# One pass over all 2176 token columns in five blocks, a phase-split depthwise convolution and a Gram-matrix norm in a two-layer decoder step

## The chip, the cores and the metric

The kernel runs on all 8 cores of one Trainium2 chip. Each core takes one prompt sequence of 2048 tokens and 16 of the 128 sample sequences of 8 tokens, so 2176 token columns, and the cores exchange nothing. The metric is the device time of the slowest core in microseconds (us). In the profile PE is TensorE, PEld its weight load, DVE is VectorE, ACT is ScalarE, POOL is GpSimd and SP is SyncE, which here only issues DMAs.

## The reference, cut to what matters

Two layers. Each has a half-step feed-forward (SwiGLU, hidden width 2816), a token mixer, a second half-step and a gated per-layer embedding. Layer 0 mixes with a multi-scale pool and a depthwise convolution of width 31; layer 1 with a short gated convolution of width 3.

```python
x = x + 0.5 * swiglu(rmsnorm(x, norm_ffn[i, 0]), w_ffn_gate_up[i, 0], w_ffn_down[i, 0])
h = rmsnorm(x, norm_mix[i])
# even: proj = h @ w_in; pooled (windows 2,4,8,16) @ pool_proj * pool_scale
#       u = va * sigmoid(ga); conv = depthwise(u, width 31) + dw_bias
#       yb = silu(layernorm(conv));  mix = concat([pa, yb]) @ w_out
# odd:  mix = (gb * depthwise(gc * xv, width 3)) @ w_out
x = x + mix
x = x + 0.5 * swiglu(rmsnorm(x, norm_ffn[i, 1]), w_ffn_gate_up[i, 1], w_ffn_down[i, 1])
gate = sigmoid(rmsnorm(x, norm_ple[i]) @ w_ple_gate[i])
emb = rmsnorm(p[i] @ w_ple_proj[i], norm_ple_proj[i])      # p: width 256 -> 1024
x = x + gate * emb
```

The final `y` is one more rmsnorm of `x`. The last rows of the pool input, the convolution input and the short convolution input are outputs too.

## The kernel before

Everything is feature-major: a tile holds 128 features on the partitions and tokens along the free dimension. A matmul takes a 128x128 weight tile and a block of token columns, and accumulates in one of eight PSUM banks. I call one 128x128 weight tile run over all columns of a walk a pass. There are 2944 passes: 2112 for the four feed-forwards, 296 for the even mixer (96 in-projection, 4 pool projection, 124 convolution, 8 layer norm sums, 64 out-projection), 256 for the odd mixer, 160 for the embeddings, 48 for the embedding norms and 72 for the sums of squares of the nine norms. Six column blocks times 2944 passes are the 17664 matmuls of the page.

The tokens go through both layers in two groups, each a whole walk with its own load of all weights (`W.reset()`, line 992): first 1152 columns in blocks of 512, 512 and 128 (the last is the sample tokens), then 1024 in blocks of 512, 384 and 128. Weights stream as float32 from HBM into a ring of 6 bf16 slots (`RING`, `WStream`, POOL's DMA queue, line 476). Only the columns of one group fit at a time into `X` (float32 residual) and `H` (bf16 normalised input or squares).

Within a stage the order is the order in which the code is written; every engine runs its own list in order, and `Sched.op` adds the waits. `x_block_final` runs the norm of a block when its residual is final: eight ACT squares into `H`, then steps in `pending`: eight matmuls with `ONES` that sum the squares over the features, Ln and Exp on ACT, and eight DVE multiplies. `tick()` takes two such steps after each matmul group, `flush()` all of them. In the first group ACT's list has the squares of all three blocks ahead of the first Ln, so the first norm waits for the last block of `X` to land.

A feed-forward runs its 22 hidden tiles in two parts of 11: gate and up (`ffn`, 16 passes per tile), then the down-projection, which adds to `X` by a DVE `scalar_tensor_tensor` for each output tile and block. The even mixer writes the gated input to `UXP`, makes 124 diagonal 128x128 matrices `DIAG` (31 taps by 4 channel tiles) and convolves with 31 accumulating matmuls per tile and block. Block by block it then takes the layer norm sums, normalises and applies Silu. `ple` has the embedding matmuls, the gate, and the sum into `X` on POOL. For the embedding norm the first down-projection of the second feed-forward computes the whole 1024-wide embedding once more (`emb_stats_mm`, 16 passes), squares it on ACT and sums it (`emb_stats_fin`, 8 passes). At the start of `ple` DVE multiplies the embedding weights by a gain row that SP has just loaded.

## Time and profile before

| | |
|---|---|
| median of 3 runs | 2985.5 us (2985.42 to 2987.16) |
| the profiled execution | 2986.43 us |
| its span, slowest core | 2984.9 us (cores: 2967.9 to 2984.9) |
| PE busy | 2778.1 us, 93% |
| DVE, ACT, POOL busy | 36%, 28%, 9% |
| mean granted TensorE clock | 0.971 of full speed |
| DMA moved | 204.33 MB, 68 GB/s on average |

Busy time is time in which at least one instruction of the engine runs. A granted clock of 1.00 is 2.4 GHz and 0.50 is 1.2 GHz, so a stretch at 0.75 spent half of its time at the lower level. The span is the time from the first to the last instruction of the core that the profile shows.

### The profile page before, as it was taken

The numbers are of one execution on the slowest core, as the hardware profiler recorded it, in microseconds if no ns is written. First come the engines' busy times: TensorE is split into PE (matmuls) and PEld (weight loads), VectorE is DVE, ScalarE is ACT, GpSimd is POOL, SyncE is SP. The second block draws the span as 40 slices with busy tenths as digits, with TensorE's granted clock in tenths as the row PEclk, the third lists the DMA queues.
The fourth block names the chain that finished last, engine by engine and source line by source line (L and its number), as shares of the span: only waits on it lengthen the run. The fifth ranks groups of instructions, "written<-read, shape, count | busy, mean of one in ns | idle before, by whom it ended". The sixth has DMA issues, their size and how long they took to land.

```text
span 2984.9 us, 42479 instructions; the slowest of 8 cores (2967.9 to 2984.9 us)
## 1 busy us (share of the span) xinstructions
PE 2778.1 (93%) x17664; PEld 1497.3 (50%) x17664; DVE 1086.6 (36%) x2309; ACT 837.6 (28%) x1671; POOL 263.9 (9%) x407
## 2 busy tenths in 40 slices
PE   2999998999889999999984999989998999999996
PEld 1554444555445555455442555555554555555553
DVE  2432454222532247522253223542225222762234
ACT  2102344222430122322143112452224202232124
POOL 0000000000220000000021000000003100000003
PEclk8999999999999999999997999999999999999998
DMA  6433411524143525153416542405341634525332
GB/s 145 82 57 61 64 30 29 89 50 78 25 72 53 96 44 86 36 89 51 77 46 148 89 75 45 73 14 97 57 78 26 110 65 74 89 46 89 64 64 75
DMA packets 62497, 204.33 MB, mean 68 GB/s; under 512 B 8288, under 2 KB 15072, under 8 KB 62304
## 3 DMA queue, kind: packets, MB, share of 16 engines
q0 software_dynamic: 44592, 179.16, 35.3%
q1 hardware_dynamic: 17712, 22.45, 2.7%
q8 instruction: 139, 2.28, 0.3%
q14 instruction: 54, 0.44, 0.1%
HBM read 371.06 MB, written 10.62 MB: 128 GB/s over the span
## 4 chain that ended last, share of the span: by engine, by line
PE 86%; DVE 4%; ACT 4%; DMA 4%; issue 1%; SPq 1%; POOL 0%; DVEq 0%; POOLq 0%; ACTq 0%
PE ps L466 86%; ACT h L421 2%; DVE h L434 2%; DMA x<-xT 2%; DMA ring<-wts 2%; DVE x L434 1%; SPq L476 1%; ACT scr L421 1%; ACT L421 0%; DVE scr L434 0%; DVE v L430 0%; ACT nrs L421 0%; DVE x L430 0%; DVE ring L430 0%; POOL x L447 0%
## 5 line engine op out<-in xcount | busy, mean ns | idle before, releaser
L466 PE MATMUL ps<-h,ring 128*128 128x512 bf16 (+2 forms) x11352 | 1790.9, 320 | 43.2 <-DVE h L434 24.2
L466 PEld LDWEIGHTS ps<-h,ring 128*128 128x128 bf16 x11352 | 963.3, 99 | 853.5 <-issue 53.5
L421 ACT ACTIVATE scr<-ps 128x512 f32<-128x512 f32 (+2 forms) x858 | 396.3, 472 | 1636.2 <-PE ps L466 1580.6
L466 PE MATMUL ps<-hid,ring 128*128 128x512 bf16 (+2 forms) x4224 | 656.7, 317 | 2.6 <-ACT esq L421 1.9
L430 DVE TENSOR_TENSOR hid<-ps,scr 128x512 bf16<-128x512 f32 (+2 forms) x528 | 282.6, 535 | 968.0 <-PE ps L466 957.3
L466 PEld LDWEIGHTS ps<-hid,ring 128*128 128x128 bf16 x4224 | 356.3, 98 | 301.9 <-ACT esq L421 2.8
L476 POOL DMA_DIRECT2D ring<-wts x298 | 157.9, 534 | 2498.1 <-PE ps L466 2463.7
L434 DVE SCALAR_TENSOR_TENSOR x<-ps,x 128x512 f32<-128x512 f32 (+2 forms) x384 | 202.0, 533 | 384.5 <-PE ps L466 381.4
L421 ACT ACTIVATE h<-x 128x512 bf16<-128x512 f32 (+2 forms) x432 | 199.0, 499 | 397.8 <-DVE x L434 237.4
L434 DVE SCALAR_TENSOR_TENSOR h<-x,par,nrs 128x512 bf16<-128x512 f32 (+2 forms) x384 | 214.0, 605 | 162.1 <-ACT nrs L421 154.6
L466 PE MATMUL ps<-h,ones 128*128 128x512 bf16 (+2 forms) x432 | 98.4, 384 | 118.8 <-ACT h L421 118.1
L466 PEld LDWEIGHTS ps<-h,ones 128*128 128x128 bf16 x432 | 41.4, 113 | 168.2 <-ACT h L421 111.3
L421 ACT ACT_TABLE_LOAD x87 | 111.6, 1283 | 29.9 <-PE ps L466 27.5
L447 POOL TENSOR_TENSOR x<-x,scr 128x512 f32<-128x512 f32 (+2 forms) x96 | 101.0, 1062 | 158.6 <-DVE scr L434 158.5
L466 PE MATMUL ps<-pt,ring 128*128 128x512 bf16 (+2 forms) x384 | 81.4, 331 | 30.3 <-DVE ring L430 19.7
L466 PE MATMUL ps<-uxp,diag 128*128 128x512 bf16 (+2 forms) x620 | 108.4, 336 | 0.0
L434 DVE SCALAR_TENSOR_TENSOR scr<-scr,ps 128x512 f32<-128x512 f32 (+2 forms) x96 | 49.5, 526 | 93.5 <-ACT scr L421 87.5
L466 PEld LDWEIGHTS ps<-uxp,diag 128*128 128x128 bf16 x620 | 55.1, 97 | 52.3
L466 PEld LDWEIGHTS ps<-pt,ring 128*128 128x128 bf16 x384 | 34.5, 102 | 62.0 <-DVE ring L430 20.4
L466 PE MATMUL ps<-ycat,ring 128*128 128x512 bf16 (+2 forms) x384 | 60.0, 317 | 0.0
L430 DVE TENSOR_TENSOR x<-ps,x 128x512 f32<-128x512 f32 (+2 forms) x96 | 49.0, 528 | 28.3 <-PE ps L466 28.3
L434 DVE SCALAR_TENSOR_TENSOR scr<-scr,par,scr 128x512 f32<-128x512 f32 (+2 forms) x96 | 57.2, 596 | 3.4
(61 smaller groups left out, 510.8 us busy)
## 6 DMA issues: line engine op xcount, KB each, us to landing
ring<-wts POOLq DMA_DIRECT2D x216, 512.0 KB, 8.1
ring<-wts POOLq DMA_DIRECT2D x80, 768.0 KB, 6.9
x<-xT SPq DMA_DIRECT2D x32, 256.0 KB, 6.7
yT<-x SPq DMA_DIRECT2D x24, 256.0 KB, 2.1
scr<-gpprow SPq DMA_DIRECT2D x8, 256.0 KB, 5.3
yT<-x SPq DMA_DIRECT2D x8, 192.0 KB, 1.9
pt<-pT POOLq DMA_DIRECT2D x4, 288.0 KB, 23.1
pt<-pT POOLq DMA_DIRECT2D x4, 256.0 KB, 12.0
```

The lines of the kernel that those rows point to most:

```text
L421: S.op("act", lambda e: e.activation(out=out, in_=in_, func=func, **kw), reads=rd, writes=[out])
L430: S.op("dve", lambda e: e.tensor_tensor(out=out, in0=in0, in1=in1, op=op), reads=[in0, in1], writes=[out])
L434: S.op("dve", lambda e: e.scalar_tensor_tensor(out=out, in0=in0, scalar=scalar, in1=in1, op0=op0, op1=op1), reads=rd, writes=[out])
L447: S.op("pool", lambda e: e.tensor_tensor(out=out, in0=in0, in1=in1, op=op), reads=[in0, in1], writes=[out])
L466: ins = e.matmul(ps_ap, l, r, start=(i == 0), stop=(i == n - 1))
L476: S.op(eng, lambda e: e.dma_start(out=out, in_=in_), reads=[in_], writes=[out], dma_sem=sem, dma_total=total, extra_deps=extra)
```

## The change

Seven things change, all in one rewrite.

1. **One walk.** `X`, `H` and the rest hold all 2176 columns; blocks are 512, 512, 512, 512 and 128 (the samples last). Every weight is loaded once. The ring becomes one space of 16384 columns in which `WStream.fill` places tiles of any width as soon as there is room.
2. **Three parts** of 8, 7 and 7 hidden tiles instead of two of 11, so that `HID` fits. The down-projection adds to `X` three times.
3. **Norm steps** wait for a modelled PE time (`pend`, `delay`) and for the block that is needed next (`ensure`), and squares go out one by one behind each residual tile.
4. **Start.** `params` is loaded ahead of `X`; only block 0 is squared and normed ahead of the first weight matmul, on ACT and DVE in turn; the weight queue waits for its last piece. The squares of blocks 1 to 4 are on POOL. Six weight tiles run over a block before the next block.
5. **Convolution.** The input `u` is written by phase (token mod 8), stored to HBM (`u_pm`) and read back with 16 channels x 8 phases on the partitions (`uc`). For each of 32 channel groups, five matmuls of 272 or 256 columns and four of 16 (sample tokens) replace the 31 taps; their weight matrices are made on DVE. The layer norm sums accumulate over the groups in two banks. Normalised rows return through HBM (`yb_pm`) while the pool half of the out-projection runs; the other half follows.
6. **Gram matrix.** The embedding norm is p' (W W') p: W W' (256x256) is made once per layer by 16 matmuls of 256 columns, and each block needs 4 + 2 matmuls instead of 16 + 8.
7. In the odd mixer one DVE multiply moves to ACT and one ACT copy is gone; the gain row is folded in during the last down-projection.

```diff
-GCOLS = [1024 + NS * TS, 1024]
-HPARTS = [list(range(0, 11)), list(range(11, 22))]
+BLOCKS = [(0, 512), (512, 512), (1024, 512), (1536, 512), (2048, 128)]
+HPARTS = [list(range(0, 8)), list(range(8, 15)), list(range(15, 22))]
+RINGC = 16384
+EVEN_ORDER = [("vg", 0), ("xa", 3), ("vg", 1), ("xa", 2), ("vg", 2), ("xa", 1), ("vg", 3), ("xa", 0)]
...
+    def lead_order(nt, lead=2):
+        out = [(t, b) for t in range(lead) for b in range(NB - 1)]
+        out += [(t, NB - 1) for t in range(lead)]
+        return out + [(t, b) for t in range(lead, nt) for b in range(NB)]
+
+    dma("sp", PAR[:, :], d_par[:, :], "psem")
+    for c in range(8):
+        x0_tk = dma("sp", X[:, c, 0:512], d_xT[:, c, 0:512], f"x0_{c}")
+    W.gate = (x0_tk,)
...
+    push_norm(0, "norm_ffn00", H, delay=0.0)
+    for b in range(1, NB):
+        c0, n = BLOCKS[b]
+        dma_group("sp", [(X[:, c, c0:c0 + n], d_xT[:, c, c0:c0 + n]) for c in range(8)], f"xsem{b}",
+                  extra=(W.tk[("gu", 0, 0, 3)],) if b == 1 else ())
+    for b in range(1, NB):
+        c0, n = BLOCKS[b]
+        for c in range(8):
+            tt("pool", H[:, c, c0:c0 + n], X[:, c, c0:c0 + n], X[:, c, c0:c0 + n], ALU.mult)
...
+                if first and pi == 0 and t == 2 and b + 1 < NB:
+                    push_norm(b + 1, next_first, H, delay=0.0)
...
+            else:
+                s0 = c0 // 8
+                dst = US[j][:, :, s0:s0 + 64].rearrange("p q s -> p s q")
+                i0 = th[:, 0:n].rearrange("p (s q) -> p s q", q=8)
+                i1 = vh[:, 0:n].rearrange("p (s q) -> p s q", q=8)
+            dve_stt(dst, i0, 1.0, i1, ALU.add, ALU.mult)
...
+            while ppq and (force or ppq[0][0] <= pet[0] or len(ppq) >= NPB):
...
+        def conv(cg):
+            w = cw_ap(cg)
+            pb = bank()
+            S.label = "even_conv"
+            items = [(pb[:, 0:ROWC], w[:, 4, :], UC[:, cg, 4:4 + ROWC], True, False)]
+            for d in range(4):
+                items.append((pb[:, 0:NSTEP], w[:, d, :], UC[:, cg, d:d + NSTEP], False, False))
+                o_ = 4 + ROWC + NS * d
+                items.append((pb[:, NSTEP:ROWC], w[:, d, :], UC[:, cg, o_:o_ + NS], False, d == 3))
+            mm_multi(items, [w[:, :, :], UC[:, cg, :]], [pb[:, 0:ROWC]])
+            act(V[:, cg, :], pb[:, 0:ROWC], AF.Identity, bias=pcol("dw_bias", cg))
...
+        def ln_mul(j):
+            dve_tt(vj(j), vj(j), rsb, ALU.mult)
+            for g in range(8 * j, 8 * j + 8):
+                act(YST[j % 2][:, g - 8 * j, :], V[:, g, :], AF.Silu, bias=pcol("ln_bias", g), scale=pcol("ln_gain", g))
+            tk = dma("sp", ysv[:, 8 * j:8 * j + 8, :], YST[j % 2][:, :, :], f"yst{j}")
+            dma("sp", YS[:, j, :, :], d_yb[j * 128:(j + 1) * 128, :, :], f"ys{j}", extra=(tk,))
...
+            a = X[:, mo, c0:c0 + n_]
+            return a.rearrange("p (q s) -> p q s", q=8) if b == SB else a.rearrange("p (s q) -> p q s", q=8)
...
+        pre = [(mo, b) for b in range(NB - 1) for mo in range(8)]
+        hooks = {4: lambda: (ln_sub(0, "dve"), ln_sub(1, "pool"), ln_sub(3, "pool"), ln_mul(0)),
+                 8: lambda: ln_mul(1),
+                 12: lambda: (ln_sub(2, "dve"), ln_mul(2)),
+                 16: lambda: ln_mul(3)}
```

**The start, on PE.** `h,ones` are the sums of squares of a block, `h,ring` the first weight matmuls. Before:

```order
L466 MATMUL ps<-h,ones 128x512 x16
L466 MATMUL ps<-h,ring 128x512 x16
L466 MATMUL ps<-h,ones 128x128 x8
L466 MATMUL ps<-h,ring 128x512 x112
L466 MATMUL ps<-h,ring 128x128 x64
```

Of the change:

```order
L492 MATMUL ps<-h,ones 128x512 x8
L492 MATMUL ps<-h,ring 128x512 x48
L492 MATMUL ps<-h,ones 128x512 x8
L492 MATMUL ps<-h,ring 128x512 x96
L492 MATMUL ps<-h,ones 128x512 x8
L492 MATMUL ps<-h,ring 128x512 x96
```

The sums of block 1 now stand behind three weight tiles (48 matmuls) of block 0, not ahead of all weight matmuls.

**The convolution, on PE.** `uxp,diag` and `uxs,diag` are the taps before, `vb,ones` and `vsq,ones` the layer norm sums, `pb` the pool output on its way into the pool projection. Before, from the end of the in-projection:

```order
L466 MATMUL ps<-uxp,diag 128x512 x124
L466 MATMUL ps<-vb,ones 128x512 x4
L466 MATMUL ps<-vsq,ones 128x512 x4
L466 MATMUL ps<-uxp,diag 128x512 x124
L466 MATMUL ps<-h,ring 128x512 x4
L466 MATMUL ps<-vb,ones 128x512 x4
L466 MATMUL ps<-vsq,ones 128x512 x4
L466 MATMUL ps<-uxs,diag 128x128 x124
```

Of the change, the same place (of the nine rows of a channel group the first three):

```order
L492 MATMUL ps<-pb_71,ring 128x512
L492 MATMUL ps<-h,ring 128x128 x8
L492 MATMUL ps<-pb_72,ring 128x512
L492 MATMUL ps<-uc,ring 128x272
L492 MATMUL ps<-uc,ring 128x256
L492 MATMUL ps<-uc,ring 128x16
```

The first convolution matmul now reads `uc`, which a DMA fills, directly behind the last in-projection; no other PE work stands between.

**The same place, on SP's queue.** `us` is the phase-ordered input, `yst` the normalised rows. Before there is nothing of the convolution:

```order
L476 DMA o_dw_s<-st_dw 512x352
L476 DMA o_dw_s<-o_ds 512x1x128
L476 DMA o_pool_s<-o_ps 512x1x128
L476 DMA scr_71<-gpprow 128x512
L476 DMA scr_72<-gpprow 128x512
```

Of the change:

```order
L508 DMA u_pm<-us_58 128x2176
L508 DMA scr_79<-st_pool 128x240
L508 DMA o_pool_s<-scr_79 128x128
L508 DMA uc<-u_pm 128x8x272 x4
L508 DMA o_dw_p<-o_dp 512x1x30
L508 DMA o_pool_p<-ptail 512x1x15
L508 DMA yb_pm<-yst_52 128x8x272
L508 DMA ys<-yb_pm 128x2176
L508 DMA yb_pm<-yst_53 128x8x272
L508 DMA ys<-yb_pm 128x2176
```

All four reads of `uc` stand behind `o_pool_s<-scr_79`, the last sample columns of the in-projection; each `ys` stands behind the landing of its own `yb_pm`, and the next `yb_pm` behind that `ys`.

## Rows read from the trace of the kernel before

**Rows 1.** The page, part 1: busy us (share of the span) xinstructions

```profile
span 2984.9 us, 42479 instructions; the slowest of 8 cores (2967.9 to 2984.9 us)
...
PE 2778.1 (93%) x17664; PEld 1497.3 (50%) x17664; DVE 1086.6 (36%) x2309; ACT 837.6 (28%) x1671; POOL 263.9 (9%) x407
```

**Rows 2.** Timeline of PE: start us, us, work (first form named), count

```profile
190.82 85.96 PE L466 MATMUL ps<-h,ring 128*128 128x512 bf16 x528
276.62 21.53 PE L466 MATMUL ps<-hid,ring 128*128 128x512 bf16 x99
...
504.63 82.51 PE L466 MATMUL ps<-h,ring 128*128 128x512 bf16 x512
586.98 3.18 PE L466 MATMUL ps<-hid,ring 128*128 128x512 bf16 x14
...
1743.10 76.58 PE L466 MATMUL ps<-h,ring 128*128 128x512 bf16 x528
1819.51 10.74 PE L466 MATMUL ps<-hid,ring 128*128 128x512 bf16 x49
```

**Rows 3.** Windows: start:end us, busy time per engine, granted clock, DMA share, GB/s

```profile
0.00:59.51 59.51, 6.82 (x17) 2.12 (x18) 5.99 (x12) 13.17 (x29) 5.65 (x14) 0.83 0.87 182
452.72:504.63 51.91, 44.07 (x232) 21.30 (x233) 25.09 (x50) 21.10 (x43) 1.59 (x3) 0.90 0.15 24
775.70:843.92 68.22, 51.30 (x265) 24.90 (x265) 34.79 (x61) 33.12 (x60) 25.89 (x23) 0.86 0.15 28
1517.70:1626.76 109.06, 57.92 (x297) 28.08 (x297) 42.87 (x77) 47.03 (x97) 33.01 (x36) 0.75 0.54 128
2256.20:2314.88 58.68, 44.79 (x264) 24.51 (x265) 30.63 (x59) 31.90 (x62) 23.57 (x23) 0.88 0.18 32
2913.30:2984.90 71.60, 46.79 (x273) 25.01 (x272) 33.89 (x70) 34.90 (x69) 25.02 (x26) 0.81 0.26 78
```

**Rows 4.** Timeline of the start, on ACT, PE and DVE [idle before <-releaser]

```profile
12.88 4.26 ACT L421 ACTIVATE h<-x 128x512 bf16<-128x512 f32 x8 [10.54 <-DMA x<-xT]
...
17.29 3.57 PE L466 MATMUL ps<-h,ones 128*128 128x512 bf16 x8 [17.29 <-ACT h L421]
...
51.09 1.70 ACT L421 ACTIVATE h<-x 128x128 bf16<-128x128 f32 x8 [17.62 <-DMA x<-xT]
...
53.97 5.39 DVE L434 SCALAR_TENSOR_TENSOR h<-x,par,nrs 128x512 bf16<-128x512 f32 x8 [39.83 <-ACT nrs L421]
...
59.51 5.61 PE L466 MATMUL ps<-h,ring 128*128 128x512 bf16 x16 [22.74 <-DVE h L434]
```

**Rows 5.** Groups by form: xcount | busy us, mean ns | idle before, releasers

```profile
L434 DVE SCALAR_TENSOR_TENSOR h<-x,par,nrs 128x512 bf16<-128x512 f32 x192 | 141.7, 774 | 125.3 <-ACT nrs L421 118.0 <-PE ps L466 7.3
L434 DVE SCALAR_TENSOR_TENSOR x<-ps,x 128x512 f32<-128x512 f32 x192 | 132.7, 691 | 332.3 <-PE ps L466 332.3
L447 POOL TENSOR_TENSOR x<-x,scr 128x512 f32<-128x512 f32 x48 | 63.4, 1329 | 88.7 <-DVE scr L434 88.7
L421 ACT ACT_TABLE_LOAD x87 | 111.6, 1283 | 29.9 <-PE ps L466 27.5 <-PEq L311 1.1
L421 ACT ACTIVATE h<-v,par 128x512 bf16<-128x512 f32 x12 | 9.7, 815 | 3.1 <-DVE v L430 3.1
L430 DVE TENSOR_TENSOR scr<-scr 128x526 f32<-128x526 f32 x12 | 8.4, 698 | 0.0
```

**Rows 6.** DMA: queues (packets, MB, share of 16 engines); issues (KB, us to landing)

```profile
q0 software_dynamic: 44592, 179.16, 35.3%
q1 hardware_dynamic: 17712, 22.45, 2.7%
...
uxs<-st_dw POOLq DMA_DIRECT2D x1, 480.0 KB, 8.6
...
o_pool_s<-o_ps SPq DMA_DIRECT2D x1, 256.0 KB, 2.7
```

More of the change, by code:

```diff
@@ L88, in pack_weights @@
 def pack_weights(inp):
-    tiles = weight_tile_list()
+    tiles = [t for t in weight_tile_list() if t[0][0] != "cw"]
     tot = sum(n for _, n in tiles)
@@ L509, in get @@
-        def get(self, key, ahead):
-            idx = self.order.index(key)
-            while self.pos <= idx:
-                assert self.free, ("no free weight slot for", key)
-                self._load_next()
-            while self.pos < len(self.order) and self.pos <= idx + ahead and self.free:
-                self._load_next()
-            return self.loaded[key]
+            self.head = 0
+            self.live = {}
+            self.nd = 0
+            self.last = {}
+            self.tk = {}
@@ L580, in s_stats, with _run, ensure, tick @@
+    def _run(st):
+        lab = S.label
+        st[2]()
+        S.label = lab
+    def ensure(b):
+        while any(st[0] <= b for st in pend):
+            _run(pend.pop(0))
+    def tick(k=2):
+        for _ in range(k):
+            if not pend or pend[0][1] > pet[0]:
+                return
+            _run(pend.pop(0))
+    def push_norm(b, gname, SQ, delay=2.0):
+        c0, n = BLOCKS[b]
+        final = gname == "norm_final"
+        box = []
+        def stats():
             S.label = "norm_" + gname
@@ new lines, in even_mixer @@
+        for oi, (t, b) in enumerate(order):
+            ensure(b)
+            kind, j = EVEN_ORDER[t]
+            S.label = "even_" + kind
+            if kind == "vg":
+                vg_item(j, b)
+            else:
+                pool_item(j, b)
+            tick(3)
+            pp_run()
+            if oi >= 10 and built[0] < CWN:
+                build_cw("dve")
+            if last[t] == oi:
+                W.done((kind, j))
+                if kind == "vg":
+                    tk = dma("sp", d_u[j * 128:(j + 1) * 128, :, :], US[j][:, :, :], f"us{j}")
+                    us_tk[j] = tk
@@ L1016, in build_program @@
-    out_sems = ["osem_a", "osem_b"] + sorted(n_ for n_ in S.sem_names if n_.startswith("ysem") or n_.startswith("yo"))
+                tt("pool", X[:, mo, c0:c0 + n], X[:, mo, c0:c0 + n], t1[:, 0:n], ALU.add)
+                sqq.append(mo)
+                if len(sqq) > 1:
+                    square(HID, sqq.pop(0), b)
+                if b == NB - 1:
+                    W.done(("pleg", l, mo))
+                tick()
+            while sqq:
+                square(HID, sqq.pop(0), b)
+            push_norm(b, next_g, HID, delay=3.0)
```

1004 lines of the change are left out of this document (483 added, 521 removed).

## The prediction

> **What bounds the kernel now.** I read the page first: PE is busy 2778.1 us of a span of 2984.9, every other engine far less [rows 1]. So PE sets the time, and the question is what PE does in that time. Busy time alone doesn't say it, because a matmul at the lower clock counts as busy for twice as long. I therefore took the price of a matmul from three stretches without a gap [rows 2]. The 528 matmuls of eleven gate/up tiles take 276.62 - 190.82 = 85.80 us (352 of 512 columns, 176 of 128). The same stretch of a later feed-forward with 16 of the 512-column ones already done takes 586.98 - 504.63 = 82.35. So 512 columns cost 3.45 / 16 = 0.2156 us, and 128 columns (85.80 - 352 x 0.2156) / 176 = 0.0563. In the second group 76.41 us hold 176 each of 512, 384 and 128, which gives 0.162 for 384.
>
> One pass of a weight tile over all columns then costs 3 x 0.2156 + 0.162 + 2 x 0.0563 = 0.9216 us, and 2944 passes 2713 us. The rest of the span, 272 us, is waiting and lower clock. The windows show where [rows 3]. The start takes 59.5. `ple` is four windows: their 88 passes (80, and 8 of norm sums) need 42.9 us in the first group and 38.2 in the second, so 25, 66 (with the change of group), 20 and 33 us (with the end) are lost. The out-projection after the convolution loses 17 in the first group: 72 passes of 0.4875 are 35.1 of its 51.9. These six are 221 of the 272; the granted clock there is 0.75 to 0.90. The feed-forwards run at full speed.
>
> **Part 1, PE's work.** The change takes away 124 convolution passes and 48 of the embedding norm; the 8 layer norm passes change shape. 2764 passes stay. A pass is now 4 x 0.2156 + 0.0563 = 0.9187 us, so 2539.3 us.
>
> To it come the new shapes. On the line between 128 and 384 columns, 256 cost 0.109 and 272 cost 0.116. The trace has no matmul of 16 columns. The same line goes down to 0.010; against that each has a weight load of its own, and the smallest matmul with one, of 128 columns, takes 0.056. I take 0.056 (128 of them are 7.2 us; the ends are 1.3 and, at twice the row, 14). The convolution is 32 x (0.116 + 4 x 0.109 + 4 x 0.056) = 24.8 us, the layer norm sums 64 x 0.116 = 7.4, the Gram matrices 32 x 0.109 = 3.5, and the six passes per layer with them 12 x 0.9187 = 11.0. Together PE has 2586 us of work, 127 less than before: about 90 from the convolution, 30 from the embedding norm, 8 from the block shape.
>
> **Part 2, the start.** Now PE's first weight matmul begins at 59.5, since DVE's first scaling waits 39.8 us for Ln and Exp, which stand on ACT behind the squares of the last block [rows 4]. Block 0 itself is there at 12.9. With the change its chain is 13.5 (params go first), sums of 3.6 from the same rows to about 17.5, Ln and Exp 1.2 (52.8, the end of the last squares, to 53.97), scaling 5.4: PE begins at about 25. But the sums of block 1 stand behind three tiles of block 0, 24 x 2 x 0.2156 = 10.3 us, so at 35.5. The weight queue carries 179.16 MB in 35.3% of the span, 170 GB/s, so a 0.52 MB tile takes 3.1 us; SP's carries 22.45 MB in 2.7%, 278 GB/s, so a block of X (2.1 MB) takes 7.5 [rows 6]. Block 1 is let go behind the fourth weight tile (13.5 + 2 + 12.4 = 28) and shares the engines with four more, so it lands at about 43. Its eight squares on POOL at 1.33 us, the row of POOL's other two-operand work [rows 5], end at 54. PE waits 18.5 there. Later blocks land ahead of their turn. With about 3 us of lower clock the start costs 46 us, where 59.5 were: half of the early begin is given back. The ends: 28 if nothing waits, 60 if block 1 comes last of all.
>
> **Part 3, the even mixer.** In-projection: a pool item of window 16 costs DVE 4 adds and one more of 0.70 [rows 5] and two small copies, about 3.8 us, against 1.95 of PE. PE may be three items ahead before it must wait for a pool result. That costs about 5.5 us for window 16, 6 for window 8 (with the eight weight builds, 640 columns each, about 0.85 by the 0.698 of 526 columns), 1 for window 4: 12 us. Before the convolution PE has nothing to do while `uc` comes back: SP gets to it when the last sample columns are evicted (0.6), two issues (1.6), and 0.56 MB in rows of 544 B. The nearest row is 256 KB in rows of 512 B, 2.7 us [rows 6], so 5 to 6; the sample part comes on POOL's queue, where 480 KB took 8.6. I take 9, and 2 for the clock after it.
>
> Convolution: per group PE has 0.776 + 0.232 = 1.01 us, DVE a weight build of 0.85 and every second time a square, about 1.05, POOL a copy of 272 columns of 0.7 (half of 1.33). Loss 6. Behind it DVE has about 1.9 of statistics, ACT 3.6 of Ln, Exp and two table loads of 1.28 [rows 5], then four times a scaling by the inverse deviation and eight Silus of 272 columns, 0.6 each, between half and all of the 0.815 of 512 [rows 5], a write and a read of HBM. DVE carries six operations of 2176 columns (2.3 each) and 32 evictions of 0.69, and with the waits between them 38 us, where PE has 27.6 of first halves. Then the second halves have 0.86 us of PE per item and DVE 0.69 + 0.70 of the next norm: 41 us against 31. Loss 20 in all.
>
> **Part 4, the rest.** In the last third of a feed-forward DVE has an eviction and a scaling per 7 matmuls: 1.465 by the rows [rows 5] against 1.51. It just fits, so I cost the third addition to X at nothing; its 56 passes are 51 us of PE, so a slip of 10% would be 5 us, 20 for the four. The ends of stages lose less than now, because the last block is 128 columns and isn't needed until two tiles of four blocks (27 us) are done: 4 each at the two embedding feed-forwards, 2 to 3 each at the other two and the odd mixer, 5 for the first `ple`. The gain row, DVE's product with it and the change of group go. The last `ple` and the end keep 17 of 33: two final norms are still behind each other at the end.
>
> Sum of losses: 46 + 12 + 11 + 6 + 20 + 8 + 7 + 5 + 17 = 132. Span 2586 + 132 = 2718. The profiled execution took 2986.43 for a span of 2984.9, so 1.5 more; it is within 1 us of the median 2985.5. I predict 2719.
>
> **A row and a rule.** Evictions into X in the out-projection, which now step over 32 bytes, and the 16 phase-ordered writes, which step over 544, I took at the contiguous 0.69 [rows 5]. No operation of the trace steps like this. The slow end is POOL's row, 1.33 for the same shape; the fast end is 0.69, since a stepped access moves no less. I take 0.69, the row of the same engine. At 1.33, 32 evictions add 20 us ahead of the fourth Silu's return and 32 more add 20 behind it, and the phase writes a few that PE's surplus hides: 42 together.
>
> The Trainium skill, Advanced Engine Details and Errata, section Memory Cachelines, says that SBUF is read in 16-byte lines and that an access pattern which finds a different line each time pays a penalty. By that rule both patterns are slow; it gives no price, and no run here shows it. It is the first rival below.
>
> **The rivals.** *Stepped accesses on DVE cost double:* 2719 + 42 = 2761. For it: X is read and written at a step of eight elements, 64 times. Against it: no row shows any such cost. *The waits come back:* PE's work falls by 127 but the 272 us stay, as starts and ends turn into the pool, HBM and statistics waits of the one long even mixer: 2586 + 272 + 1.5 = 2860. For it: `uc`, `yst` and DVE queues stand in a row with nothing else for PE. Against it: 144 us of the old loss is `ple` and its changes, which have 5 blocks to overlap now. *The two trips through HBM make it slower:* conv and layer norm wait for four reads, and four write-read pairs stand behind each other on SP. At p us per transfer that is 4p against 34 us of convolution, and 8p against the 38 us of first halves; 12p = 72 + 267 is where the whole gain is gone, p = 28 us, ten times the 2.7 us row, though `uc` has only about twice the bytes. With p = 30 it is about 3007. *The change doesn't do what it says* can only touch single parts: if the 16-column matmuls cost 0.11, it is 7 us.
>
> **How the numbers follow.** The forecast 0.66, with 2670 to 2755 by the ends of the start, of the gap (6 to 20) and of the last thirds. Stepped accesses 0.17, waits come back 0.09, HBM trips 0.02, and 0.06 that it is even below 2670, since almost all estimates of waits could be hidden by a bank or two. From 2660 to 2815 leaves out under 0.2. A measurement can tell 0.2%, 6 us, from no change. All but the HBM rival are far below: faster 0.97, same 0.01, slower 0.02.
>
> **What would show it.** PE: about 2600 us of work; first weight matmul near 25, then one wait on POOL's squares of 15 to 20 us; a gap of about 10 us between the last `h,ring` of the in-projection and the first `uc`; group spacing near 1.05 us in the convolution. DVE: `x<-ps,x` with 8x64 columns at 0.69 or nearer 1.33 decides the first rival. A `ple` without a wait at its start and at a clock near 1. It is wrong if the feed-forwards lose their full clock, if 256-column matmuls don't lie on the line, or if the weight stream, half as dense, still makes PE wait.

## The result, and the profile after

The changed kernel takes 0.9496 [0.9468, 0.9523] of the time before: 2835.5 us where 2985.5 were, 150 us less, and 116 us more than the 2719 forecast. In some executions several cores show a lower granted clock for a time (two of the four runs, so that the median of all is 2944.8); those are left out here and in the experiments, e13_xcontig has one run without it, and e6_ensure, whose best run (2826 us) shows it on cores 2, 3, 6 and 7 (2818 to 2825 us), is read from its other cores.

The page's first part, span and PE (busy us, share, instructions); it answers [rows 1]:

```profile
span 2834.2 us, 34662 instructions; the slowest of 8 cores (2819.0 to 2834.2 us)
PE 2644.0 (93%) x14264; PEld 1283.1 (45%) x14264; DVE 1182.1 (42%) x1978; ACT 735.9 (26%) x1255; POOL 279.1 (10%) x396
```

PE's share is 93% as before, so this row doesn't show where the forecast failed. The stages do. Windows of the slowest core: start; in-projection with the gap; convolution; out-projection; one feed-forward; first `ple`; last `ple` and end (busy us and instructions per engine, granted clock, DMA share, GB/s). They answer [rows 3]:

```profile
0.00:181.06 181.06, 132.84 (x681) 62.26 (x682) 56.26 (x103) 42.14 (x64) 41.00 (x55) 0.92 0.48 100
556.16:698.31 142.15, 100.29 (x509) 46.47 (x507) 97.15 (x168) 70.22 (x87) 10.95 (x18) 0.87 0.44 79
698.31:732.30 33.99, 31.86 (x354) 26.28 (x354) 20.79 (x41) 25.21 (x51) 18.69 (x34) 0.91 0.13 10
732.30:847.77 115.47, 83.01 (x353) 34.75 (x354) 101.48 (x106) 46.11 (x81) 9.96 (x3) 0.82 0.18 48
847.77:1347.83 500.06, 500.06 (x2729) 243.84 (x2727) 174.93 (x298) 99.75 (x178) 29.75 (x56) 1.00 0.24 41
1347.83:1462.60 114.77, 91.10 (x442) 42.23 (x440) 57.12 (x88) 60.05 (x100) 44.70 (x41) 0.90 0.07 13
2708.50:2834.20 125.70, 91.86 (x452) 43.21 (x449) 59.89 (x98) 63.52 (x108) 44.49 (x40) 0.86 0.20 73
```

A stage's loss is its length less its matmuls at full-rate prices [rows 2]; in the convolution a channel group counts as the 0.89 us at which the groups follow each other. The first `ple` has 88 passes of 0.9187 us, 80.8, so of 114.77 it loses 34. The same for all stages, and its spread over the cores 0, 1, 3, 5, 6 and 7, whose matmul records are complete:

| stage | loss forecast | loss after, slowest core | six cores |
|---|---|---|---|
| start | 46 | 56 | 51 to 56 |
| in-projection and gap | 12 + 11 | 50 | 40 to 50 |
| convolution | 6 | 5 | 4 to 5 |
| layer norm and out-projection | 20 | 50 | 49 to 50 |
| first `ple` | 5 | 34 | 33 to 34 |
| last `ple` and end | 17 | 44 | 44 |
| four feed-forwards, odd mixer | 8 + 7 | 12 | 12 to 16 |
| sum | 132 | 251 | |

2834.2 - 251 leaves 2583 us of matmul work, where 2586 were forecast. This figure is counted with the prediction's own prices, so by itself it tests only the counts and the convolution; the feed-forward window tests the prices. There PE is busy for all of 500.06 us at a clock of 1.00, and by the prices its matmuls need 499.7. PE's work is right; the waits are 119 us too low.

Costs of single operations, grouped by line and shape (count | busy, mean ns | idle before), answering [rows 5]:

```profile
L455 ACT ACTIVATE pa<-ps,par 128x512 bf16<-128x512 f32 x16 | 39.4, 2463 | 3.3 <-PE ps L492 3.3
L471 DVE SCALAR_TENSOR_TENSOR us<-scr,scr 128x512 bf16<-128x512 f32 x16 | 37.5, 2345 | 11.7 <-ACT scr L455 11.7
L464 DVE TENSOR_TENSOR x<-ps,x 128x512 f32<-128x512 f32 x96 | 87.3, 951 | 14.6 <-PE ps L492 14.5
L464 DVE TENSOR_TENSOR v<-v,scr 128x2176 f32<-128x2176 f32 x6 | 15.2, 2531 | 0.1
L464 POOL TENSOR_TENSOR v<-v,scr 128x2176 f32<-128x2176 f32 x2 | 9.7, 4887 | 0.0
L476 DVE TENSOR_SCALAR scr<-scr 128x272 f32<-128x272 f32 x1 | 4.2, 4225 | 0.0
L492 PE MATMUL ps<-pb,ring 128*128 128x512 bf16 x16 | 7.0, 440 | 17.4 <-DVE pb L464 7.9 <-DVE pb L471 6.0 <-DVE scr L480 3.4
```

The writes that step over 544 bytes cost 2.35 us on DVE and 2.46 on ACT, where I took 0.69. Of the 96 evictions into X, 64 step over 32 bytes; with 0.69 for the other 32 they come to (87.3 - 22.1) / 64 = 1.02.

PE's timeline at the start with POOL's squares of block 1 (start, length, instructions merged, in brackets the idle time before and what ended it), answering [rows 4]; and the gap before the convolution with POOL's and SP's DMA issues there:

```profile
17.91 3.57 PE L492 MATMUL ps<-h,ones 128*128 128x512 bf16 x8 [17.91 <-DVE cmaskb L480]
28.35 12.26 PE L492 MATMUL ps<-h,ring 128*128 128x512 bf16 x48 [6.87 <-DVE h L471]
53.47 8.01 POOL L464 TENSOR_TENSOR h<-x 128x512 bf16<-128x512 f32 x8 [32.13 <-DMA x<-xT]
61.53 3.59 PE L492 MATMUL ps<-h,ones 128*128 128x512 bf16 x8 [20.92 <-POOL h L464]
698.31 4.92 PE L492 MATMUL ps<-uc,ring 128*128 128x272 bf16 x36 [24.23 <-DMA uc<-st_dwc]
```

```profile
677.37 12.31 SPq L508 DMA_DIRECT2D uc<-u_pm  x4
690.25 0.90 POOL L508 DMA_DIRECT2D uc<-st_dwc  x1 [16.03 <-DMA uc<-u_pm]
696.49 0.87 POOL L508 DMA_DIRECT2D uc<-st_dwc  x1 [1.83 <-DMA uc<-u_pm]
```

POOL's loads of the sample states each wait for the read of `uc`, though they write other columns: `Sched.region` takes the span from the first to the last byte of an access, and the two interleave in one tensor.

`ple`, and the out-projection on PE and then DVE:

```profile
1363.82 1.89 PE L492 MATMUL ps<-h,ring 128*128 128x512 bf16 x8
1372.95 3.60 PE L492 MATMUL ps<-hid,ones 128*128 128x512 bf16 x8 [7.24 <-ACT hid L455]
748.13 5.58 PE L492 MATMUL ps<-pa,ring 128*128 128x512 bf16 x16 [5.08 <-DVE x L464]
780.97 12.25 PE L492 MATMUL ps<-ys,ring 128*128 128x512 bf16 x44 [3.50 <-DVE x L464]
809.75 3.59 PE L492 MATMUL ps<-h,ones 128*128 128x512 bf16 x8 [7.75 <-ACT h L455]
813.14 7.29 PE L492 MATMUL ps<-ys,ring 128*128 128x512 bf16 x32
```

```profile
733.36 4.22 DVE L476 TENSOR_SCALAR scr<-scr 128x272 f32<-128x272 f32 x1
768.32 27.07 DVE L464 TENSOR_TENSOR x<-ps,x 128x512 f32<-128x512 f32 x27
798.74 0.75 DVE L471 SCALAR_TENSOR_TENSOR h<-x,par,nrs 128x512 bf16<-128x512 f32 x1 [3.35 <-ACT nrs L455]
814.80 0.75 DVE L471 SCALAR_TENSOR_TENSOR h<-x,par,nrs 128x512 bf16<-128x512 f32 x1 [2.80 <-ACT nrs L455]
```

The eight matmuls behind such a wait take 3.6 us, where the eight of `h,ring` take 1.89. In the out-projection DVE has no idle time from 733 to 795 us. Then a block takes it 814.80 - 798.74 = 16.1 us, of which 2.8 are idle, while PE needs 8.6.

### The profile page after: what moved, and what is told of

Read it like the earlier page. It is cut to its first block, busy times and chain, and to the rows that moved or that the text cites. A ratio compares the mean times of both kernels' runs of the same rounds, so it can differ in the third digit from the quotient of the medians.

```text
span 2834.2 us, 34662 instructions; the slowest of 8 cores (2819.0 to 2834.2 us)
## 1 busy us (share of the span) xinstructions
PE 2644.0 (93%) x14264; PEld 1283.1 (45%) x14264; DVE 1182.1 (42%) x1978; ACT 735.9 (26%) x1255; POOL 279.1 (10%) x396
## 4 chain that ended last, share of the span: by engine, by line
PE 84%; DVE 8%; DMA 3%; ACT 2%; POOL 1%; issue 1%; SPq 0%; DVEq 0%; POOLq 0%; ACTq 0%
PE ps L492 84%; DVE h L471 2%; DVE x L464 2%; DMA x<-xT 1%; DVE scr L464 1%; POOL x L464 1%; ACT scr L455 1%; DVE us L471 1%; DVE scr L471 1%; DVE x L471 1%; DVE v L464 1%; ACT L455 0%; DMA ring<-wts 0%; DMA uc<-u_pm 0%; DMA scr<-st_sc 0%
## 5 line engine op out<-in xcount | busy, mean ns | idle before, releaser
L492 PE MATMUL ps<-h,ring 128*128 128x512 bf16 (+1 forms) x9120 | 1711.9, 349 | 16.2 <-DVE h L471 9.4
L492 PEld LDWEIGHTS ps<-h,ring 128*128 128x128 bf16 x9120 | 823.4, 99 | 887.5 <-issue 26.6
L455 ACT ACTIVATE scr<-ps 128x512 f32<-128x512 f32 (+1 forms) x665 | 353.0, 536 | 1553.7 <-PE ps L492 1528.8
L464 DVE TENSOR_TENSOR hid<-ps,scr 128x512 bf16<-128x512 f32 (+1 forms) x440 | 269.0, 611 | 990.3 <-PE ps L492 984.3
L492 PE MATMUL ps<-hid,ring 128*128 128x512 bf16 (+1 forms) x3520 | 653.5, 347 | 0.0
L471 DVE SCALAR_TENSOR_TENSOR x<-ps,x 128x512 f32<-128x512 f32 (+1 forms) x480 | 282.1, 607 | 261.8 <-PE ps L492 261.2
L471 DVE SCALAR_TENSOR_TENSOR h<-x,par,nrs 128x512 bf16<-128x512 f32 (+1 forms) x320 | 215.2, 714 | 134.7 <-ACT nrs L455 131.9
L455 ACT ACTIVATE h<-x 128x512 bf16<-128x512 f32 (+1 forms) x244 | 134.2, 565 | 224.7 <-DVE x L471 127.6
L492 PE MATMUL ps<-h,ones 128*128 128x512 bf16 (+1 forms) x280 | 65.7, 383 | 58.9 <-POOL h L464 20.9
L464 POOL TENSOR_TENSOR x<-x,scr 128x512 f32<-128x512 f32 (+1 forms) x80 | 88.9, 1123 | 143.9 <-DVE scr L471 143.3
L464 DVE TENSOR_TENSOR x<-ps,x 128x512 f32<-128x512 f32 (+1 forms) x112 | 91.3, 855 | 15.1 <-PE ps L492 14.9
## 6 DMA issues: line engine op xcount, KB each, us to landing
uc<-u_pm SPq DMA_DIRECT2D x4, 544.0 KB, 14.1
```

The source lines that it names most:

```text
L455: S.op("act", lambda e: e.activation(out=out, in_=in_, func=func, **kw), reads=rd, writes=[out])
L464: S.op(eng, lambda e: e.tensor_tensor(out=out, in0=in0, in1=in1, op=op), reads=[in0, in1], writes=[out])
L471: S.op("dve", lambda e: e.scalar_tensor_tensor(out=out, in0=in0, scalar=scalar, in1=in1, op0=op0, op1=op1), reads=rd, writes=[out])
L492: ins = e.matmul(ps_ap, l, r, start=st, stop=sp)
```

## The experiments

Each is the changed kernel with one edit unless it says otherwise; "after" is the changed kernel. Losses are taken as above, and a spread is over the cores with complete records.

### The norm sums in `ple`

**e1_delay**

```diff
-            push_norm(b, next_g, HID, delay=3.0)
+            push_norm(b, next_g, HID, delay=10.0 if b < NB - 2 else 3.0)
```

> Only change to the changed kernel: in `ple` the norm sums of blocks 0 to 2 come 10 us of matmul work behind the block, not 3. Theory (they stand too early in PE's list, ahead of squares that tanh, DVE, POOL and ACT deliver one after the other; PE idles, then runs at half clock): the waits of `hid,ones` on ACT of 3.5 to 7.2 us go for three of the five blocks of each `ple`, the loss of the first `ple` falls from 34 us to about 12 and that of the second from 44 to about 27, so 2835 becomes about 2796. Rival (the chain of DVE, POOL and ACT in `ple` is itself longer than PE's 2.16 us per tile, so the wait only moves to the next block's H): within 10 us of 2835.

Measured: 2838, 2841 and 2865 us, ratio 0.9543 [0.949, 0.9596], and the sums stand where they stood:

```profile
1359.27 1.89 PE L492 MATMUL ps<-h,ring 128*128 128x512 bf16 x8
1368.42 3.19 PE L492 MATMUL ps<-hid,ones 128*128 128x512 bf16 x8 [7.26 <-ACT hid L455]
```

The delay alone has no effect, so my theory fell in this form. Something else runs the step: the next block begins with `ensure(b)`, which runs every queued step of blocks up to b, the next norm's too.

**e6_ensure** and **e15_ensure3**

```diff
-    def ensure(b):
-        while any(st[0] <= b for st in pend):
+    def ensure(b, gname=None):
+        while any(st[0] <= b and gname in (None, st[3]) for st in pend):
...
-            ensure(b)
+            ensure(b, f"norm_ple{l}")
...
-            push_norm(b, next_g, HID, delay=3.0)
+            push_norm(b, next_g, HID, delay=10.0 if b < NB - 2 else 3.0)
```

(e15_ensure3 has the first two edits and keeps 3.0.)

> In `ple`, `ensure(b)` at the start of a block runs every queued norm step of blocks up to b, and so the sums of the next norm that the block before has just queued, whatever their delay. Only change to the changed kernel: in `ple` it runs only the steps of the norm that `ple` itself reads, and the delay of the next norm's sums is 10 us. Theory (this call, not the delay, puts the sums at the block's end): the waits of `hid,ones` on ACT go in three of the five blocks of each `ple`, the first `ple` loses about 12 us where it lost 34, the second about 27 where it lost 44, and 2835 becomes about 2796. Rival (the chain of DVE, POOL and ACT is itself the bound): the same idle time stands elsewhere in `ple` and the time is within 8 us of 2835.

> The `ensure` edit alone, with the old delay of 3 us. Theory (`ensure` forced the sums to the block's end, 3 us of PE work earlier than the delay asked; the chain of tanh, DVE, POOL and ACT is 7 us behind PE): with 3 us the wait of `hid,ones` shrinks from 3.5 to 7 us to under 4 but does not go, `ple` loses about 25 us in place of 34, about 2820. Rival (the delay alone would have done): 2835 as before. Second rival (3 us are enough): as the run with both, about 2800.

Measured, e6_ensure: cores 0, 1, 4 and 5 take 2794.8, 2787.7, 2800.0 and 2793.0 us, where after they took 2827.0, 2819.0, 2833.0 and 2830.7: 31 to 38 less. In two further runs cores 0 to 3 take 2788 to 2799. The first `ple` loses 15 us where it lost 34, the last 30 where it lost 44. e15_ensure3: 2814.5, ratio 0.9419 [0.9405, 0.9433], losses 21 and 34. The first rows are e6_ensure, the last e15_ensure3, core 0 of each:

```profile
1368.60 1.89 PE L492 MATMUL ps<-hid,ones 128*128 128x512 bf16 x8
1390.04 1.89 PE L492 MATMUL ps<-hid,ones 128*128 128x512 bf16 x8
```

```profile
1365.97 3.57 PE L492 MATMUL ps<-hid,ones 128*128 128x512 bf16 x8 [3.02 <-ACT hid L455]
```

The call placed the sums, as expected, and with it mended the delay matters: 3 us leave a wait of 3.02 and the lower clock, 10 us leave neither. Of the 33 us of both stages, the call alone gives (34 - 21) + (44 - 34) = 23, the delay 10 more.

### The convolution's input

**e2_uc**

```diff
-UCC = 4 + NSTEP + NS + 4 * NS
+UCC = 4 + NSTEP + NS
...
+    UCS = alloc("ucs", [128, CG, 4 * NS], BF16, at=z1 + CG * UCC * 2)
...
+        dma("pool", UCS[:, :, :], d_stdc[:, :, :], "ud")
...
                     us_tk[j] = tk
+                    if j == 3:
+                        load_uc(2)
+                        load_uc(3)
+                elif 0 < t < 5:
+                    load_uc(t // 2)
```

`UCS` is loaded in `late_loads`, ahead of the mixer; `load_uc(j)` clears the pad columns on POOL and reads quarter j.

> Only change to the changed kernel: the sample states of the convolution get a tensor of their own, loaded ahead of the even mixer, and each quarter of `uc` is read back as soon as its `us` is written, while PE still has in-projection tiles. Theory (the gap of 24.2 us is a queue effect: four reads of 0.56 MB that share the engines, and sample states that wait for them although they touch other bytes): the gap falls to 1 to 3 us, 2835 becomes about 2812. Rival (the last trip through HBM, write 4.3 us and read back, is the gap whatever the order): the gap stays above 10 us and the time above 2823.

Measured: 2821.7 us, ratio 0.9454 [0.9433, 0.9474], 14 us less. PE's wait in front of the convolution:

```profile
672.59 0.60 PE L493 MATMUL ps<-uc,ring 128*128 128x272 bf16 x2 [2.42 <-ACT scr L456]
```

24.23 us became 2.42, and no DMA ends it any more: the gap was the order of the queues and the false dependency, which this run doesn't part. The in-projection with the gap loses 26 to 29 us where it lost 40 to 50, 18 less on average. But the convolution loses 6 to 12 where it lost 4 to 5 (on the slowest core its first layer norm sums wait 4.6 us for DVE), so some 14 of the 22 us reach the end.

### Stepped accesses

**e3_qmajor**

```diff
-                dst = US[j][:, :, s0:s0 + 64].rearrange("p q s -> p s q")
-                i0 = th[:, 0:n].rearrange("p (s q) -> p s q", q=8)
+                dst = US[j][:, :, s0:s0 + 64]
+                i0 = th[:, 0:n].rearrange("p (s q) -> p q s", q=8)
...
-                    dst = PA[:, c, :, s0:s0 + 64].rearrange("p q s -> p s q")
+                    dst = PA[:, c, :, s0:s0 + 64]
```

> Only change to the changed kernel: the phase-ordered writes of `us` and `pa` run in the order of the destination (64 contiguous bf16) and step over 32 bytes in the source, where they stepped over 544 bytes in the destination. Theory (a write that steps over 544 bytes is what costs 2.35 us on DVE and 2.46 on ACT; a 32-byte step costs about 1.0 as the evictions into X do): `us` falls to about 1.0 us, `pa` to about 1.1, the in-projection's loss from 26 us to about 12, and 2835 becomes about 2820. Rival (any access that finds a new line for each element costs the same, read or write): `us` and `pa` stay above 2 us and the time within 5 us of 2835.

Measured: 2824.5 us, ratio 0.9465 [0.9448, 0.9482], and

```profile
L471 DVE SCALAR_TENSOR_TENSOR us<-scr,scr 128x512 bf16<-128x512 f32 x16 | 17.4, 1089 | 24.5 <-ACT scr L455 24.5
L455 ACT ACTIVATE pa<-ps,par 128x512 bf16<-128x512 f32 x16 | 11.0, 689 | 5.4 <-PE ps L492 5.4
L492 PE MATMUL ps<-pb,ring 128*128 128x512 bf16 x14 | 5.8, 415 | 13.0 <-DVE pb L471 8.6 <-DVE scr L480 2.3 <-DVE pb L464 2.1
```

In the destination's order each DVE write takes 1.26 us less and each ACT write 1.77, 20 and 28 us in sum; `us` came out as expected, `pa` cheaper. Little of it reaches PE: its wait for pool results falls from 17.4 to 13.0 (two of the 16 records are missing), the in-projection with the gap loses 36 to 44 where it lost 40 to 50, 7 less on average, and the time falls by 11. Most of it lay beside PE's work.

**e5_pa_natural** and **e7_pe_steps**

```diff
-    PA = alloc("pa", [128, 4, 8, ROWC], BF16, at=z0)
+    PA = alloc("pa", [128, 4, TCOLS], BF16, at=z0)
...
-                    dst = PA[:, c, :, s0:s0 + 64].rearrange("p q s -> p s q")
-                    src = pq[:, 0:n].rearrange("p (s q) -> p s q", q=8)
-                act(dst, src, AF.Copy, scale=pcol("pool_scale", c))
+                act(PA[:, c, c0:c0 + n], pq[:, 0:n], AF.Copy, scale=pcol("pool_scale", c))
```

```diff
-            dve_tt(xv(mo, b), po, xv(mo, b), ALU.add)
+            xo = X[:, mo, c0:c0 + n_]
+            dve_tt(xo, pb[:, 0:n_], xo, ALU.add)
```

The first diff is e5_pa_natural; in e7_pe_steps (the second) `cols` returns `pa` and `ys` rearranged "p q s -> p s q", so PE steps and X doesn't.

> Only change to the changed kernel: `pa` stays in token order, so its 16 ACT evictions are contiguous and so are the 32 evictions into X of the first halves of the out-projection; the 32 of the second halves still step over 32 bytes. Theory (stepped evictions are what makes the out-projection lose 50 us and, by ACT, a part of the in-projection's 26): the first halves save 32 x 0.31 = 10 us and the in-projection up to 10, so 2835 becomes 2815 to 2825. Rival (the first halves wait for the statistics, the Silus and HBM, not for DVE): the out-projection's loss stays above 45 us and the time above 2828.

> Only change to the changed kernel: in the out-projection the matmuls read `pa` and `ys` in token order, stepping over 544 bytes, so PSUM and X are in token order and all 64 evictions into X are contiguous. Theory (the step costs DVE 0.31 us per eviction and DVE sets the pace there; PE reads stepped operands at its usual price): the evictions fall from 1.0 to 0.69 us, the out-projection's loss of 50 us to about 35, 2835 becomes about 2820. Rival (PE pays for the step as DVE and ACT do): a 512-column matmul takes 0.5 us or more in place of 0.2156, 256 matmuls add 70 us or more, about 2890. Second rival (the waits on ACT's squares and on HBM set the pace, not DVE): PE as before and the time within 5 us of 2835.

Measured, e5_pa_natural: 2829.5 at best, ratio 0.9504 [0.9468, 0.954], which can't be told from after; the out-projection loses 44 to 47 where it lost 49 to 50, so the rival was nearer. e7_pe_steps: 2974 us, ratio 0.9978 [0.9948, 1.0009], the out-projection loses 186. By form, and a window in it:

```profile
L492 PE MATMUL ps<-ys,ring 128*128 128x512 bf16 x128 | 118.1, 1097 | 0.0
L464 DVE TENSOR_TENSOR x<-ps,x 128x512 f32<-128x512 f32 x96 | 66.2, 690 | 168.9 <-PE ps L492 168.9
760.00:800.00 40.00, 40.00 (x45) 5.43 (x43) 16.56 (x15) 12.44 (x24) 0.00 (x0) 0.50 0.24 75
```

PE pays for the step more than DVE did (its first rival), 118.1 / 128 = 0.92 us a matmul at a granted clock of 0.50. So this run did not isolate DVE's price, and the next does.

**e13_xcontig**

```diff
-            return a.rearrange("p (q s) -> p q s", q=8) if b == SB else a.rearrange("p (s q) -> p q s", q=8)
+            return a.rearrange("p (q s) -> p q s", q=8)
```

> Only change to the changed kernel: the 64 evictions into X of the out-projection are contiguous. It leaves out the return from phase order to token order, so the tokens of the four prompt blocks come out permuted; the amount of work is the same. Theory (the step over 32 bytes costs DVE 0.3 to 0.4 us per eviction, and DVE is the bound of the out-projection from the layer norm on): evictions of 0.69 us, 64 x 0.35 = 22 us less on DVE, the stage's loss from 49 us to about 30, 2835 becomes about 2816. Rival (the layer norm's six operations of 2.5 us, POOL's port and the waits for Ln and Exp are the bound): the loss stays above 40 us and the time above 2826.

Measured: 2824.9 us, evictions of 0.69, and the out-projection loses 36 to 37 where it lost 49 to 50:

```profile
L464 DVE TENSOR_TENSOR x<-ps,x 128x512 f32<-128x512 f32 x96 | 63.3, 687 | 24.3 <-PE ps L492 24.2
```

The step is worth 13 us of the 30 by which that stage was mis-sized, between the theory and its rival. The whole falls by 11. With DVE faster PE waits 5.4 us in this stage for `ys` to come back from HBM, which it did not after.

### The rest of the out-projection

**e9_outdelay** and **e10_port**

```diff
-            push_norm(b, next_g, H)
+            push_norm(b, next_g, H, delay=6.0 if b < NB - 2 else 2.0)
```

```diff
-            tt(eng, vj(j), vj(j), mub, ALU.subtract)
+            S.op(eng, lambda e: e.tensor_tensor(out=vj(j), in0=vj(j), in1=mub, op=ALU.subtract),
+                 reads=[vj(j), mub, var[:, 0:n]], writes=[vj(j)])
```

> Only change to the changed kernel: in the out-projection the norm sums of blocks 0 to 2 come 6 us of matmul work behind the block, not 2. Theory (DVE bounds the second halves with 8 evictions of 1.0 us and 8 scalings of 0.7 per block, 13.6 us, and idles 2.7 us more at each block's end because the scalings queue up behind Ln and Exp while evictions could run): the idle time goes, the out-projection's loss falls from 49 us to about 40, 2835 becomes about 2826. Rival (PE's half clock after each wait for squares is the price, not DVE): the waits of `h,ones` on ACT go, and with the clock the loss falls to 30 or less, 2816. Second rival: within 4 us of 2835, since DVE's sum of work stays.

> Only change to the changed kernel: POOL's two subtractions of the layer norm wait until DVE has made the variance. Theory (DVE's one-input operation on 272 columns takes 4.23 us where its neighbours take 0.44, because POOL's 4.89 us subtraction beside it keeps it from the memory port the two share): it falls to about 0.45, Ln begins 3.8 us earlier, and 2835 becomes about 2831 to 2835. Rival (the 4.2 us is the operation's own price, or a wait of another kind): it stays at 4 us or more.

Measured, e9_outdelay: the out-projection loses 42 to 43, some 6 less, but the next feed-forward 2 to 4 more. Start and in-projection, which differ from run to run, lose 3 more on average, so the time is 2836 (0.9492 [0.9478, 0.9506]), which is what the second rival named. e10_port: 2844, ratio 0.9518 [0.9499, 0.9537], slower if anything. DVE, then POOL:

```profile
731.03 0.30 DVE L476 TENSOR_SCALAR scr<-scr 128x272 f32<-128x272 f32 x1
738.71 6.81 DVE L464 TENSOR_TENSOR v<-v,scr 128x2176 f32<-128x2176 f32 x1
731.49 11.75 POOL L946 TENSOR_TENSOR v<-v,scr 128x2176 f32<-128x2176 f32 x2 [1.29 <-DVE scr L476]
```

The small operation falls from 4.22 to 0.30, so POOL's subtraction had held it. But one of DVE's products over 2176 columns now takes 6.81 in place of 2.43: the blocking moved to the next operation that shares the port, and lost 4.4 us there. The Trainium skill, SBUF — State Buffer, section SBUF: two separate sides, says that a GpSimd operation holds a port pair for the whole instruction against DVE operations in a two-port mode or with two SBUF inputs. The row of the product, which has two SBUF inputs, agrees; whether the small operation, with one, runs in a two-port mode, no row shows.

### The start

**e4_gate**, **e8_start** and **e11_start2**

```diff
-                  extra=(W.tk[("gu", 0, 0, 3)],) if b == 1 else ())
+                  extra=(x0_tk,) if b == 1 else ())
```

e8_start has this too, and makes the squares of the next block behind tile 4 on ACT and DVE in turn. e11_start2:

```diff
+    W.limit = 3
     W.fill()
     W.gate = ()
+    x1_tk = dma_group("sp", [(X[:, c, 512:1024], d_xT[:, c, 512:1024]) for c in range(8)], "xsem1",
+                      extra=(W.tk[("gu", 0, 0, 1)],))
+    W.limit = len(wtiles)
+    W.gate = (x1_tk,)
+    W.fill()
+    W.gate = ()
```

> Only change to the changed kernel: the load of block 1 of X waits for block 0 of X, not for the fourth weight tile, so it shares the DMA engines with the first weights. Theory (PE's 20.9 us wait at 61.5 us is the late landing of block 1 and the eight squares on POOL behind it): block 1 lands near 30 instead of 53 us, the wait falls to under 6 us, the first weight tile comes about 4 us later, and 2835 becomes about 2822. Rival (the start is bound by bytes, weights and X together, so what block 1 gains the weights lose): the wait moves to `ring` on the weight queue and the time stays within 5 us of 2835.

> Change to the changed kernel: block 1 of X waits for block 0 only, and the squares of blocks 1 to 4 are made by ACT and DVE in turn behind the fifth tile of the block before, not by POOL. Theory (POOL's 8 x 1.0 us of squares are the second half of PE's wait for block 1): the wait at 61.5 us goes entirely, a further 3 to 6 us below the run that moves the load alone, about 2816 to 2820. Rival (bytes are the bound): no better than the run that moves the load alone.

> Change to the changed kernel: block 1 of X is loaded behind the second weight tile and ahead of the fourth, weight tiles 3 to 7 wait for it, blocks 2 to 4 wait for the seventh tile, and ACT and DVE make the squares of block 1. Theory (the start is bound by the order of the bytes: PE needs three weight tiles, then block 1, and the rest only at 3.45 us a tile): block 1 lands at 36 to 40 us, PE's wait at 61 us falls from 21 us to under 5, the start's loss from 51 to 56 us to about 35, 2835 becomes about 2816. Rival (the DMA engines reach no more than about 170 GB/s there, so tiles 3 to 7 come late): PE waits for `ring` 10 us or more and the time stays above 2828.

Measured, e4_gate: 2835.9 at best, ratio 0.955 [0.9348, 0.9752]; the wait for POOL is still 17.2 to 19.3 us, because block 1 now shares the engines with seven weight tiles and the other blocks (POOL's squares begin at 51.7 us, 53.5 after). The rival was right on the time, though the wait stays with POOL and doesn't move to `ring`. e8_start: 2853.6 at best, ratio 0.9602 [0.9433, 0.977], slower, and the start loses 70 to 74; with the squares on ACT and DVE at the end of each block, every block waits 3 to 5 us for them and 4.8 for the scaling. e11_start2: 2824.8, ratio 0.9454 [0.9435, 0.9473]:

```profile
44.48 5.31 PE L492 MATMUL ps<-h,ring 128*128 128x512 bf16 x16 [3.81 <-DMA ring<-wts]
53.07 3.57 PE L492 MATMUL ps<-h,ones 128*128 128x512 bf16 x8 [3.28 <-DVE h L464]
68.05 12.22 PE L492 MATMUL ps<-h,ring 128*128 128x512 bf16 x47 [3.24 <-DVE h L471]
```

One wait of 20.9 us became three of 3 to 4, the start's loss falls from 51 to 56 to 39 to 48. This run changes three things: the order of the loads, the engines of block 1's squares (ACT and DVE, not POOL) and the place of its sums, a tile later. What helps is above all the order of need over both queues: block 1 lands at 37.0 us on the slowest core, so by my estimate POOL's 8.01 us of squares would have ended near 45 too, ahead of the sums at 53. It gave a little over half of what I expected.

### All together

**e12_all** has e2, e3, e6, e9, e10 and e11; **e14_all2** leaves e10 out, takes `pa` from e5 and reads the last quarter of `uc` behind the last pool item:

```diff
-                    if j == 3:
-                        load_uc(2)
-                        load_uc(3)
-                elif 0 < t < 5:
+                else:
                     load_uc(t // 2)
```

> All edits that keep the computation, together: sample states apart and early reads of `uc`; `us` and `pa` written in the destination's order; `ensure` in `ple` by norm and delay 10 us; the out-projection's delay of 6 us; POOL's subtractions behind the variance; the start in the order of need. Theory (the losses are separate and add up: gap 13 to 20, phase writes 5 to 10, `ple` 33, out-projection 9, port 0 to 4, start 18): 2835 - 90 = about 2745. Rival (each wait that goes uncovers the next, above all in the in-projection, where DVE is the bound, and in the out-projection): above 2770.

> The combination again, with three differences: `pa` in token order in place of the destination's order (first halves contiguous), the last read of `uc` issued behind the sample state of the last pool item, and POOL's subtractions as in the changed kernel. Theory (SP's queue held the sample state of the last pool item back behind a read of `uc` that waited, which cost up to 7 us at the head of the convolution on some cores, and 32 contiguous evictions save 5 us): 2764 becomes 2748 to 2755. Rival (the in-projection is bound by DVE, so contiguous `pa` evictions and the other order only move its waits): within 4 us of 2764.

Measured, e12_all: 2765.5, ratio 0.9257 [0.9242, 0.9273]. e14_all2: 2756.5, ratio 0.9223 [0.921, 0.9237], 79 us below after and 229 below before; the best here. Both lie between their theory and their rival, e14_all2 2 us above its theory. In e12_all core 1's first layer norm sums waited 6.87 us (0.7 to 5.0 on the others), behind DVE, which waited 8.35 for a sample state; its load stood on SP's queue behind a read of `uc` that waited. In e14_all2 the convolution loses 2; its other losses on core 1 are 39 at the start, 22 in the in-projection, 40 in the out-projection, 16 and 31 in `ple`. So start, in-projection and convolution are at or below the forecast, and what is still missing stands in the out-projection (40 where 20 were forecast) and in `ple` and the end (47 where 22 were). Alone, e2 gave 14, e3 11, e6 about 35 and e11 11, 71 in sum against 79 here with e5, e9 and the later read besides, so the causes add up.

## Why the prediction was wrong

**Part 1 was right.** 2586 us of work forecast, 2583 found. The nine matmuls of a convolution group take 0.66 us (0.776 forecast), so the 16-column ones were nearer the low end, and a group is 0.89 us apart, not 1.01.

**Part 4, the step that failed most: "5 for the first `ple`" and "17" for the last.** They lost 34 and 44, 56 us too much in all. I argued that five blocks overlap, and did not follow `ensure(b)` inside `ple`: it empties the queue of the next norm at every block, so PE stops 3.5 to 7 us ahead of the sums of each of the first four blocks and runs at 1.2 GHz behind the stop. Of the first `ple`'s 34 us, 23.7 are idle PE (114.77 - 91.10), the rest is the lower clock. e1_delay showed that the delay alone moves nothing, e15_ensure3 that the call is 23 of the 56 us, e6_ensure that call and delay together are 33. Behind it the first `ple` still loses 15, the last one and the end 30; what of the latter is the two final norms, no run separates. This wait is rival 2's ("the waits come back"), in a place that I had named as evidence against it. Its time, 2860, was nearer to the result than mine, and the even mixer, to which it gave the waits, lost 105 us where I had 49.

**Part 3, "loss 20 in all" in the out-projection.** It was 50. Stepped evictions are 13 of the 30 missing (e13_xcontig), the sums' place 6 (e9_outdelay). The remaining 11 are open: POOL's hold on the port kept DVE some 4 us, but e10_port moved it without taking anything off PE. My count had DVE as the bound of the first halves at 38 us; they take 49 (732.3 to 780.97), with evictions of 1.02 and not 0.69 and six wide operations of 2.53 and not 2.3. I gave the second halves 41 us where four blocks of 16.1 us make 64.

**Part 3, "12" for the in-projection and "9, and 2" for the gap.** 40 to 50 where 23 were forecast. The read of `uc` was taken as one transfer of 5 to 6 us beside a sample part of 8.6; it is four that share the engines, and the sample part came behind them and not beside, by a dependency that bounding ranges invented. e2_uc gives 18 back here, 3 of which the convolution loses again. PE's waits for pool results, 17.4 against 12, are the rest that a row shows.

**Part 2, 46 at the start.** 51 to 56. The wait is the one forecast in kind and place, POOL's squares, 20.9 us where 18.5 were. That its length came out so near is partly luck: PE began at 28.35 and not at 25, POOL's squares took 8.01 us and not 10.6, and block 1 landed at 53 us and not at 43: the rates of 170 and 278 GB/s that I took for weights and X are those of each queue alone, and the page gives 200 for both in the first 71 us. e4_gate shows that letting block 1 go earlier hardly makes it land earlier, e11_start2 that another order of both queues does.

**The row and the rule.** The Trainium skill's Memory Cachelines section (Advanced Engine Details and Errata) was right against my row: both patterns, which step in SBUF, are slower. (ACT's read that steps over 32 bytes in PSUM is not: 0.69 in e3_qmajor, and 0.69 for the contiguous `pa` of e5_pa_natural.) My first rival had the mechanism; its price of 1.33 us lies between the 32-byte step, 1.02, and the 544-byte step, 2.35. By the stages the two together are about 13 + 7 us (e13_xcontig, e3_qmajor) where that rival gave 42, so the mechanism I rejected was not what the forecast missed most.

**Of the marks I named**, PE's work and the start's single wait came out (20.9 us, just above the 15 to 20); the spacing of the convolution groups (0.89 and not 1.05), the gap of 10 us and a `ple` near full clock did not, and the evictions of 1.02 lie halfway between 0.69 and 1.33. The feed-forwards kept their full clock. The rival of the two trips through HBM needed 28 us per transfer; the medians are 14.1 for a read of `uc`, 4.4 and 3.9 for `yb_pm` and `ys`.

## What to carry to other kernels

A step that is queued for later runs at the earliest of all the calls that may run it: before you cost a wait at nothing, list every call that empties the queue. Where PE's work shrinks, cost each wait that stays twice, once as idle time and once as the lower clock behind it. A layout that is read in another order than it is written puts a step on one engine; take its price from a run on that engine, since here it went from nothing (ACT reading PSUM at 32 bytes) to 1.8 us a write (ACT writing SBUF at 544).

## What the runs showed of the hardware

- 512 bf16 written at a step of 544 bytes: 2.35 us on DVE and 2.46 on ACT; in the destination's order with a 32-byte step in the source 1.09 (source in SBUF) and 0.69 (source in PSUM). Evictions with X read and written at 32 bytes 1.02, contiguous 0.69.
- PE reading 512 moving columns at 544 bytes: 0.92 us at a granted clock of 0.50. Contiguous ones take 0.2156 at the full rate and (813.14 - 809.75) / 8 = 0.42 at the lower one. In e7_pe_steps the granted clock is 0.50, 1.2 GHz, in a window in which PE is busy for all of its 40.00 us.
- One POOL operation of 4.9 us delayed a DVE operation of 272 columns from 0.30 to 4.22 us, or one of 2176 columns from 2.43 to 6.81 (e10_port), whichever came beside it.
